# Modulation half rows in a recurrence stage: ScalarE copies them, TensorE adds the bias; two stage-end waits for stores moved

## The edit

The first stage's rows move to another place of the arena (that of the later `vtok`), and its GpSimd no longer waits for their store; GpSimd and ScalarE wait for it early in the GLA stage. Each fold gets a second product into the same bank, a row of ones by the bias row, of which one partition is now loaded instead of nine copies; ScalarE copies the finished half row out, in its own order of work, and VectorE's add is gone. GpSimd stores the last sample state and the last row as the last things of the GLA stage, and waits for these and the prompt state only in the next stage, before its first tile.

```diff
@@ -411,6 +411,8 @@
         CGROUPS = 4
         KSTEPS = KC // CGROUPS
         FIRST_ROWS, LAYER_ROWS = 2, 6
+        first_rows_at = 5 * GH * N + NT * GH * GDK
+        late = {}
         conditioning = lambda: Arena(arena_buf, arena_w)(KC, NS_TOK, at=arena_w - KC * NS_TOK)
         rows_of_cgroup = lambda j: slice(NS_TOK * j, NS_TOK * (j + 1))
 
@@ -427,13 +429,14 @@
         def stage_ada():
             A = Arena(arena_buf, arena_w)
             G6 = FIRST_ROWS
-            rows, bias = A(G6 * D), A(G6 * D)
+            rows, bias = A(G6 * D, at=first_rows_at), A(G6 * D)
             cT = A(KC, NSEQ)
             parts = A(2, D)
             cond = conditioning()
             base = reserve(G6 * RING)
             c_in, bias_in, cond_ready = mark("u_turn_in0", 16).sem, mark("ada_bias_io", 32).sem, mark("u_copied", 2).sem
             row_done, rows_saved = sem("mod_row_done"), bias_in
+            late["first_rows"] = (rows_saved, 32)
             colT_ps, colT_done = mark("u_turn_ps", 1).sem, mark("u_turned", 2).sem
             parts_done, rows_ps = mark("q_var__ada_parts", G6), mark("qT_ps__ada_rows_ps", G6)
 
@@ -451,7 +454,6 @@
 
                 e.wait_ge(row_done, G6)
                 e.dma_start(d["mod"][:, 0:G6 * D], rows[0:NSEQ]).then_inc(rows_saved, 16)
-                e.wait_ge(rows_saved, 32)
 
             def act(e):
                 e.wait_ge(c_in, 16)
@@ -585,6 +587,10 @@
                     turner.steps(e, HEAD_TURNS, VEC_TURNS)
 
             def pool(e):
+                if (l, which) == (0, 0):
+                    e.wait_ge(*late["state"])
+                    e.wait_ge(*late["last_state"])
+                    e.wait_ge(*late["last_row"])
                 e.wait_ge(*rows_in(64))
                 for t, np_ in TILES:
                     e.wait_ge(*x_gained(t + 1))
@@ -773,13 +779,14 @@
 
                 def bias_in(r):
                     q = (FIRST_ROWS + r) * D
-                    e.dma_start(mod_row(r), d["ada_b"][:, q:q + D].broadcast_to([NSEQ, D])).then_inc(mod_io.sem, 16)
+                    e.dma_start(mod_row(r)[0:1], d["ada_b"][:, q:q + D]).then_inc(mod_io.sem, 16)
 
                 def row_out(r):
                     q = (FIRST_ROWS + r) * D
                     e.wait_ge(*rows_done(2 * r + 2))
                     e.dma_start(d["mod"][:, q:q + D], mod_row(r)).then_inc(mod_io.sem, 16)
 
+                e.wait_ge(*late["first_rows"])
                 state_in(0)
                 state_in(1)
                 bias_in(0)
@@ -793,17 +800,23 @@
                 state_in(3)
                 e.dma_start(d["o_gla_p"].rearrange("h k v -> k h v"),
                             states[:, NCHUNK % 3].rearrange("p (h v) -> p h v", h=GH)).then_inc(sp_out, 16)
-                for h in range(GH):
+                def state_out(h):
                     e.wait_ge(ds_done, NCHUNK + 4 * (h + 1))
                     v = S0_of(h).rearrange("p (b v) -> p b v", b=DEC_B)
                     e.dma_start(d["o_gla_s"][:, h].rearrange("b k v -> k b v"), v).then_inc(s_out[h % 2], 16)
+
+                for h in range(GH - 1):
+                    state_out(h)
                 e.wait_ge(*mod_io(16 * MROWS))
-                for r in range(MROWS):
+                for r in range(MROWS - 1):
                     row_out(r)
-                for h in range(2):
-                    e.wait_ge(s_out[h], 32)
-                e.wait_ge(*mod_io(16 * 2 * MROWS))
-                e.wait_ge(sp_out, 16)
+                e.wait_ge(*mod_io(16 * (2 * MROWS - 1)))
+                e.wait_ge(s_out[0], 32)
+                e.wait_ge(s_out[1], 16)
+                state_out(GH - 1)
+                row_out(MROWS - 1)
+
+            late["last_row"], late["last_state"], late["state"] = mod_io(16 * 2 * MROWS), (s_out[1], 32), (sp_out, 16)
 
             def pe(e):
                 def head_product(m):
@@ -885,8 +898,12 @@
 
                 def mod_fold(i):
 
+                    r, h = divmod(i, 2)
+                    e.wait_ge(*mod_io(16 * (r + 1)))
                     e.wait_ge(*parts_done(i + 1))
-                    e.matmul(ps[0:NS_TOK, 4, :], K["fold"], parts, start=True, stop=True).then_inc(rows_ps.sem, 1)
+                    e.matmul(ps[0:NS_TOK, 4, :], K["fold"], parts, start=True, stop=False)
+                    e.matmul(ps[0:NS_TOK, 4, :], K["chunk"][0:1, 0:NS_TOK], mod_row(r)[0:1, h * 512:(h + 1) * 512],
+                             start=False, stop=True).then_inc(rows_ps.sem, 1)
 
                 mod_slot = ring.taken
                 ring.taken += RING * MROWS
@@ -1014,13 +1032,24 @@
                         e.wait_ge(*parts_ps(i // 2 + 1))
                     e.activation(parts, ps[:, 4, :], ACT.Copy).then_inc(parts_done.sem, 1)
 
+                def mod_row_made(i):
+
+                    r, h = divmod(i, 2)
+                    e.wait_ge(*rows_ps(i + 1))
+                    e.activation(mod_row(r)[:, h * 512:(h + 1) * 512], ps[0:NSEQ, 4, :], ACT.Copy).then_inc(rows_done.sem, 1)
+
                 for t, np_ in TILES:
+                    if t:
+                        mod_row_made(t - 1)
                     if t == 4:
                         for i in range(4, UNITS - 1):
                             mod_parts(i)
+                            mod_row_made(i)
                     e.wait_ge(ovar, t + 1)
                     e.activation(rstd[0:np_], rstd[0:np_], ACT.Sqrt).then_inc(ostd, 1)
                     mod_parts(t if t < 4 else UNITS - 1)
+                    if t == 4:
+                        mod_row_made(UNITS - 1)
                     e.wait_ge(oT_ps, t + 1)
                     v = ps[:, 0:2, :].rearrange("p b (k n) -> p (b k) n", k=4)
                     e.activation(hT[:, :, cols(t, np_)], v[:, :, 0:np_], ACT.Copy).then_inc(oT_done, 1)
@@ -1144,14 +1173,6 @@
                     ins.then_inc(ds_done, 1)
                     e.wait_ge(ds_done, n + 1)
 
-                def mod_row_made(i):
-
-                    r, h = divmod(i, 2)
-                    e.wait_ge(*mod_io(16 * (r + 1)))
-                    e.wait_ge(*rows_ps(i + 1))
-                    o = mod_row(r)[:, h * 512:(h + 1) * 512]
-                    e.tensor_tensor(o, ps[0:NSEQ, 4, :], o, ALU.add).then_inc(rows_done.sem, 1)
-
                 mask_att(0, P)
                 next_state(0)
                 for t in range(4):
@@ -1168,8 +1189,6 @@
                         S_(e.memset(attT[:, 0], 0.0))
                         mask_att(4, NS_TOK)
                     normalise(t, P)
-                    if t:
-                        mod_row_made(t - 1)
                     turner.turn(e, 53 + 2 * t, 54 + 2 * t)
                 for h in range(GH):
                     if h:
@@ -1194,8 +1213,6 @@
                     if h == GH - 1:
                         turner.turn(e, 69, HEAD_TURNS)
                         normalise(4, NS_TOK)
-                    mod_row_made(3 + h)
-                mod_row_made(UNITS - 1)
                 columns_out(e, 0, 5, *colT_ps(1), colT_done.sem, 2, 4)
 
             return sp, pe, act, dve, pool
```

## The computation

```python
cond = jax.nn.silu(c)
for l in range(DEPTH):                                   # 2 layers
    mod = (cond @ p['ada_w'][l] + p['ada_b'][l])[:, None, :]
    shift1, scale1, gate1, shift2, scale2, gate2 = jnp.split(mod, 6, axis=-1)
    hm = x * (1 + scale1) + shift1
    out, s_fin = gla_mixer(hm, gla_init[j], ...)         # l == 0
    ...
    x = layer_norm(ALPHA * x + gate1 * out, ...)
    hf = x * (1 + scale2) + shift2
    ffn = peer(hf, ...)
    x = layer_norm(ALPHA * x + gate2 * ffn, ...)

def step(s, inp):                                        # in gla_recurrence, chunks of 64 tokens
    log_decay, ds = inp
    return jnp.exp(log_decay)[..., None] * s + ds, s
s_fin, s_start = lax.scan(step, s0, (b_last, d_state))
o_inter = einsum('bnthk,nbhkv->bnthv', qd, s_start)
return o_intra + o_inter, s_fin
```

## Baseline

| | |
|---|---|
| median of 3 runs | 4383.22 us (4380.03 to 4388.48) |
| the profiled execution | 4382.22 us, span 4380.5 us, granted clock 0.923 |
| PE, VectorE (DVE), ScalarE (ACT), GpSimd (POOL) busy | 3770.2, 2908.3, 1394.7, 1558.8 us |

### Its profile

How to read it: one execution, slowest core, us unless ns; L and a number is a source line. 1 busy time by engine, 2 the same in 40 slices (tenths; PEclk the granted TensorE clock), 3 DMA queues, 4 the chain that set the end, 5 groups by cost and what they waited for, 6 DMA issues and landing times. The chain is left out here.

```text
span 4380.5 us, 56269 instructions
## 1 busy us (share of the span) xinstructions
PE 3770.2 (86%) x17933; PEld 2890.3 (66%) x17933; DVE 2908.3 (66%) x6264; ACT 1394.7 (32%) x2274; POOL 1558.8 (36%) x1355
## 2 busy tenths in 40 slices
PE   6997869688999999999489857788579999999994
PEld 4543334367999999999246624344569999999993
DVE  2444558885777777777545512588967777777776
ACT  2100023395333333333112200233673333333331
POOL 0000012294454454455200042112864444544543
PEclk8997889798999999999779976899899999999997
DMA  7887855488899988898477786655468988889884
GB/s 267 278 279 256 282 178 204 156 333 294 301 311 313 305 311 312 304 313 280 152 246 237 220 297 210 217 191 170 176 232 283 312 305 312 309 308 312 308 304 138
DMA packets 482756, 1151.30 MB, mean 263 GB/s; under 512 B 45662, under 2 KB 252527, under 8 KB 479264
## 3 DMA queue, kind: packets, MB, share of 16 engines
q1 hardware_dynamic: 275060, 673.39, 44.7%
q0 software_dynamic: 102272, 366.71, 23.7%
q10 hardware_dynamic: 105296, 109.71, 7.6%
HBM read 952.54 MB, written 197.09 MB: 262 GB/s over the span
## 5 line engine op out<-in xcount | busy, mean ns | idle before, releaser
L1784 PE MATMUL ps<-h_parts_d,u_parts_d 128*128 128x384 f32 x6144 | 1081.3, 335 | 10.5 <-issue 10.5
L1784 PEld LDWEIGHTS ps<-h_parts_d,u_parts_d 128*128 128x128 f32 x6144 | 1072.4, 188 | 16.1 <-issue 11.3
L1796 PE MATMUL ps<-v_parts_d,a_parts_d 128*128 128x512 f32 x4608 | 1057.5, 390 | 0.0
L1796 PEld LDWEIGHTS ps<-v_parts_d,a_parts_d 128*128 128x128 f32 x4608 | 864.2, 188 | 177.0
L274 PE MATMUL ps<-ring,hT 128*128 128x512 f32 (+1 forms) x1344 | 602.5, 607 | 17.6 <-DMA arena<-in_peer_keyT 7.6
L1932 DVE TENSOR_TENSOR u_parts_d<-ring,u_parts_d 128x1024 fp32r<-128x1024 f32 x256 | 313.2, 1224 | 421.1 <-ACT u_parts_d L1831 421.1
L1901 POOL DMA_INDIRECT arena<-in_peer_v,arena x256 | 375.9, 1468 | 409.7 <-DVE arena L1970 351.2
L1833 ACT ACTIVATE v_parts_d<-ring 128x1024 fp32r<-128x1024 f32 x256 | 271.2, 1062 | 725.5 <-PE ps L1796 725.5
L274 PEld LDWEIGHTS ps<-ring,hT 128*128 128x128 f32 (+1 forms) x1344 | 241.5, 183 | 370.6 <-issue 357.6
L1901 POOL DMA_INDIRECT hT<-u_rows,arena x256 | 372.4, 1455 | 157.3 <-issue 97.5
L1901 POOL DMA_INDIRECT x<-in_peer_v,arena x64 | 221.7, 3465 | 504.2 <-DVE arena L1970 483.7
(11 more groups left out here) (306 smaller groups left out, 4075.6 us busy)
## 6 DMA issues: line engine op xcount, KB each, us to landing
ring<-in_peer_uT SPq DMA_DIRECT2D x256, 512.0 KB, 5.9
ring<-in_peer_v SPq DMA_DIRECT2D x256, 512.0 KB, 6.8
arena<-in_peer_uT SPq DMA_DIRECT2D x186, 512.0 KB, 5.5
u_rows<-arena SPq DMA_DIRECT2D x440, 128.0 KB, 4.0
ring<-in_ada_w SPq DMA_DIRECT2D x96, 512.0 KB, 7.6
gates_dense<-arena ACTq DMA_DIRECT2D x24, 2048.0 KB, 6.5
x<-gates_dense ACTq DMA_DIRECT2D x64, 768.0 KB, 12.2
u_rows<-arena SPq DMA_DIRECT2D x76, 512.0 KB, 6.4
```

The source lines that it names most:

```text
L1784: mm = e.matmul(ps[:, tt % 2, 0:ND], w[:, m], hR[:, v, k], start=(k == 0 and n == 0), stop=(k == KC - 1 and n == 2))
L1796: mm = e.matmul(ps[:, 2 + 2 * i + g, :], aR[:, a, tt, cols(i, P)], vR[:, tt, v, g * 512:(g + 1) * 512], start=(begins and n == 0), stop=(e ...
```

## On the chip

New time over old: 0.9936, so faster.

The kernel after took 4358.74 us (median of 5 runs, 4350.29 to 4361.09), the kernel before in the same comparison 4387.29 us (5 runs); the ratio is 0.9936, with a 95% interval of 0.9922 to 0.9951, so about 28 us less. The profiled execution of the kernel after took 4355.51 us, with a span of 4353.8 us, 26.7 us under the span before.

The account below looks back on a forecast made before the run. Bound by in-order chains between engines and stage ends, not an engine at its peak. First stage end 3.4, recurrence 10 and second stage end 4 sum to 17 us off 4383: about 4366 us, range 4356 to 4377.

Parts of the forecast that it names:

- The recurrence: Prompt tiles and sample heads: ScalarE makes the half row right behind the fold, ending TensorE's 33.8 us of waits; net gain 10 us.
- shed work: Recurrence: work taken off VectorE, counted with three waits by the sample heads; 5 us gained together.
- the waits in the sample heads: Recurrence: three waits where transfers of expert rows hold VectorE too; 5 us gained together with VectorE's shed work.
- the bias products: Each fold: a second product of the same kind, costing 1.05 us for two passes; part of about 4 us lost.
- the later square root: Recurrence: ScalarE's square root waits behind fold and copy; part of about 4 us lost on the path.
- First stage end: End of the first stage: without GpSimd's wait for its store some 3.4 us go, and nothing should take them back.
- Second stage end: Start of the close stage: GpSimd's wait for the last store goes; 4 us counted of TensorE's 7.51 us idle.
- no gain: Whole kernel: square root and longer folds eat the recurrence's gain, transfers the second stage end's; 4385 us; slower 0.03.

## Review

### Why the direction was right and the terms were not

**The main cause.** The gain is the early release of one bank of the memory that TensorE's products go to (`ps`). TensorE's next modulation products need bank 4; before, VectorE freed it behind a whole normalisation, and TensorE stood for some 7 us in each of four units and 5.3 us in the last (33.8 us in all). With ScalarE copying the half row right behind the fold (the product that puts the half row together), these waits fell to 0.7 us, and two tiles of the recurrence that had taken 45.00 us took 26.35. The half rows alone, with both old stage-end waits in place, took 4358.82 us against 4381.52 us (ratio 0.9954, interval 0.9937 to 0.9970), about 20 us less and the time of the whole change within the noise. With the copy put back on VectorE at the old place, and all else of the change left in, the time was 4378.73 us (ratio 0.9991, 0.9979 to 1.0003): no gain was left that can be told from none.

**The recurrence: right mechanism, term too small.** The prediction took 9 us from two waits of VectorE, 6.29 and 4.22 us, added 5 us for shed work and the waits in the sample heads, and took 4 us off for the bias products and the later square root: net 10. The profiles show 18.65 us in two prompt tiles alone (45.00 to 26.35 us) and about 10 in the sample heads. The second figure is loose: the heads took 85.2 to 92.2 us in the four kernels with an early release and 92.6 to 95.1 in the three with a late one, and with as much work on VectorE as before they took 92.15 us early against 92.59 us late. So a gain of the early release is shown in the prompt tiles and not in the heads. What was mis-sized:

- Two waits of VectorE were read and six stood there: 6.29, 4.25, 1.04, 1.03, 4.22 and 1.92 us, 18.75 us, of which 1.74 us were left. The wait of 4.25 us at the statistics is the same delay a second time: the output products behind the late ones came late and slow.
- The clock. TensorE's granted clock over the two tiles was 0.73 before and 1.00 after. Behind waits of 7 us the modulation products started at 1.2 GHz and took 3.64 and 3.36 us; without the wait they run at 2.4 GHz and take 1.92 us. So TensorE was busy 24.92 us instead of 31.91, for about the same work. The waits bought a second loss, and the prediction priced only the first. The Trainium skill, "TensorE: Matmul & The Clock Gate", section "HAM oscillation — how this bites in real kernels", describes this for waits for data between groups of products: each group starts at the lower clock again. The trace agrees, 0.73 against 1.00; that the wait here is for a bank and not for data makes no difference to it. In the sample heads the clock stayed low either way, 0.66 before and 0.69 after. (The prediction put it at 0.77 or less wherever the change acts; in the close stage it was 0.92.)
- The costs. The bias product did take 1.04 us for its two passes at full clock (1.91 us at the lower one), as forecast, but in the prompt tiles it lay beside VectorE's work, which is now the longer chain (24.07 of 26.35 us busy). The square root, feared to wait behind fold and copy, started 0.1 us or less behind the end of VectorE's statistics in the prompt tiles; only at the sample tile did VectorE wait for it, 2.37 us.

**VectorE's shed work is a small term.** With a fill of 0.65 us put on VectorE at each of the eight places, the time was 4362.95 us, about 4 us over the kernel with the half rows alone, for 5.2 us of fills. The two ranges overlap (10.5 to 21.5 us and 13 to 28 us under the kernel before), so the 4 us are not clear of the noise.

**First stage end: 3.4 us forecast, nothing came.** The prediction held that TensorE's 4.42 us of idle time were the wait for the store, because GpSimd's sequencer was named as what ended it. That row names the drain, and the drain waits for the same thing. With the wait gone the second stage still started at 44.91 us, 5.1 us behind the issue of a store that took 4.9 us to land. With the drain replaced by a plain rise of the semaphore it started 0.1 us behind the last engine.

**Second stage end: 4 us forecast, about 1 us in the traces, none in the time.** The prediction took GpSimd's wait for the last store to be what held the close stage, and counted 4 of 7.51 us. ScalarE's last copy and the close stage stood 7.46 us apart before and 5.68 us after, but 5.73 us with the old waits and the half rows. Counted from the landing of the last row's store, the close stage started 1.9 us later in the two kernels with the old waits and 0.9 us later in the four without them that kept the drain: that 1 us is what the moved wait brought, and the drain held the rest. The moved waits alone measured 0.9994 (0.9984 to 1.0004). With GpSimd's drain left out as well the gap was 0.49 us. It was also right that transfers take part of such a gain back: there TensorE waited 4.26 us for its weights. The time of that run, 4354.33 us against 4379.52, leaves open what it brought over the change as made.

**Why the sum came near.** Forecast 17 us, measured about 28, and 4358.74 us lies in the low part of the range of 4356 to 4377. Two terms of 3.4 and 4 us all but failed to come, and one of 10 measured about 20 by itself (13 to 28) and some 25 in the profiles (18.65 and 9.9, less 3.8 that the kernel after came later). The errors went opposite ways; that they left the time within the range is luck, while the direction is not. The time of 4385 us that was named for no gain does not follow from its own terms: 4383 less most of 3.4 us is 4380 to 4383.

**Left open.** How the recurrence's gain divides between clock and shorter wait was read from the trace and not tried by itself. Nor was a copy on VectorE ahead of its normalisation tried: the runs show that a release right behind the fold pays, and not that it has to be ScalarE that gives it. Why the old waits cost the close stage 1 us on top of the landing was not looked into.

### What to carry to other kernels

When one engine waits for another to free a bank, ask where in the freeing engine's order the release stands, and give it to an engine that is idle there, even at the price of more work elsewhere. Price a wait of TensorE by all the waits that it hands on, in every row, and by the clock of the work behind it, not by one row. A wait that stands just ahead of a drain may be the drain's own: look whether the transfer's landing would still end the stage once the wait is gone.

### What was not expected of the hardware

GpSimd's drain lasted until the transfers that GpSimd itself had issued had landed, with no wait for them in the program. In the kernel after the store was issued at 39.78 us, landed 4.9 us later and the next stage started at 44.91 us; at the later stage end the store was issued at 441.71 us, landed 5.8 us later and the next stage started at 448.45 us. The issues of these two stores (KB, us from issue to landing):

```profile
mod_rows<-arena POOLq DMA_DIRECT2D x1, 72.0 KB, 4.9
```

```profile
mod_rows<-arena POOLq DMA_DIRECT2D x1, 36.0 KB, 5.8
```

In the four kernels with a drain and without the wait, the first store took 4.1 to 4.9 us to land and the second stage started 0.1 to 0.2 us behind each landing, so the start follows the landing and not a fixed time from the issue (4.3 to 5.1 us). At the later stage end it followed by 0.9 us in all four. With no drain the next stage started 2.9 us before the first store's landing (issued at 41.90 us, 4.3 us to land, start at 43.32) and 3.3 us before the later one's (issued at 443.13 us, 5.6 us to land, start at 445.44). The row of the store on GpSimd is 0.55 us long and tells nothing of this; the Trainium skill, "Perfetto Trace Analysis", section "DMA Instruction — SWDGE (GPSIMD)", says that such a row ends when the descriptors are written and not when the data have moved, and the trace agrees, 0.55 us against 4.9. Whether the drains of other engines wait for their own transfers in the same way was not tried.
